# A two-block transformer kernel whose normalised input, x, constants and vectors lie 32 bytes nearer to the beginning of their SBUF partitions

### What does this kernel compute?

```python
def first_block(x, ...):
    for l in range(DEPTH):                       # DEPTH = 2, x is [1, 256, 1024]
        x = x + 0.5 * swiglu(rms_norm(x, ffn1_norm[l]), ffn1_w1[l], ffn1_w2[l])   # 1024 -> 2 * 2816 -> 1024
        x = x + hybrid_mixer(rms_norm(x, mix_norm[l]), ...)
        x = x + 0.5 * swiglu(rms_norm(x, ffn2_norm[l]), ffn2_w1[l], ffn2_w2[l])
    return rms_norm(x, final_norm)

def second_block(x, ...):
    for l in range(DEPTH):
        x = x + rms_norm_2(hybrid_mixer_2(rms_norm_2(x, attn_pre_norm[l]), ...), attn_post_norm[l])
        x = x + rms_norm_2(conv_ffn(rms_norm_2(x, ffn_pre_norm[l]), ...), ffn_post_norm[l])
    return x
```

### What does the change do?

The idle tensor ahead of `x` shrinks from 48 to 40 floats in each partition, and the idle tensor behind `sin2` grows from 24 to 32. All that is declared between them, `x`, `h_hi`, `h_lo`, `const`, `vec`, `scr`, `sq`, `acc`, `std`, `rinv`, `trig1`, `cos2` and `sin2`, starts 32 bytes earlier in each partition. `raw`, `w_hi` and `w_lo` ahead of them, and `hid_hi` and everything else behind them, stay where they were. No instruction is added, removed or put in another order.

```diff
         raw = sbuf("raw", [P, RAW_SLOTS, 16 * P])
         w_hi = sbuf("w_hi", [P, SPLIT_SLOTS, 16 * P], F32R)
         w_lo = sbuf("w_lo", [P, SPLIT_SLOTS, 16 * P], F32R)
-        sbuf("offset_h", [P, 48])
+        sbuf("offset_h", [P, 40])
         x = sbuf("x", [P, KT, T])
         h_hi = sbuf("h_hi", [P, KT, T], F32R)
         h_lo = sbuf("h_lo", [P, KT, T], F32R)
...
         cos2 = sbuf("cos2", [P, T])
         sin2 = sbuf("sin2", [P, T])
-        sbuf("offset_hid", [P, 24])
+        sbuf("offset_hid", [P, 32])
```

### What does the profiler show before the change?

One profiled execution on the slowest core, in us unless ns is written; L12 is line 12 of the kernel. 1 busy time (PEld: TensorE's weight loads), 2 busy tenths in 40 slices (PEclk: granted clock), 3 DMA queues, 4 the chain that ended last, 5 costly groups with the idle time before them and its releaser, 6 DMA issues.

```text
span 2025.1 us, 39527 instructions
## 1 busy us (share of the span) xinstructions
PE 1950.3 (96%) x15240; PEld 1848.8 (91%) x15240; DVE 1391.0 (69%) x2058; ACT 1162.3 (57%) x1847; POOL 142.8 (7%) x153
## 2 busy tenths in 40 slices
PE   7999999999999999999999999999899999898998
PEld 7999988999999999988999999876899998678997
DVE  5665798676655665788666656874699477748973
ACT  5444686564445444676565445765666458656753
POOL 1053100010000001100010001000200010002000
PEclk9999999999999999999999999997999999899999
DMA  5545444455555545443455545440255544304553
GB/s 215 207 170 190 156 151 136 153 188 197 196 169 197 205 171 198 163 151 125 157 182 208 194 158 175 167 146 21 103 189 184 197 144 158 124 24 145 207 170 120
DMA packets 53533, 329.80 MB, mean 163 GB/s; under 512 B 5936, under 2 KB 6704, under 8 KB 27952
## 3 DMA queue, kind: packets, MB, share of 16 engines
q1 hardware_dynamic: 53424, 328.34, 46.9%
HBM read 327.27 MB, written 1.05 MB: 162 GB/s over the span
## 4 chain that ended last, share of the span: by engine, by line
PE 66%; DVE 9%; issue 9%; ACT 6%; DMA 3%; DVEq 3%; POOLq 3%; POOL 1%; ACTq 0%; SPq 0%
PE bank L663 16%; PE bank L665 16%; PE bank L664 16%; PE bank L716 5%; DVE w_lo L642 4%; DMA raw<-in_w 3%; ACT w_hi L603 2%; PE bank L678 1%; PE bank L680 1%; PE bank L1657 1%; PE bank L687 1%; PE bank L1673 1%; PE bank L1651 1%; PE bank L1674 1%; PE bank L1675 1%
## 5 line engine op out<-in xcount | busy, mean ns | idle before, releaser
L642 DVE TENSOR_TENSOR w_lo<-raw,w_hi 128x2048 fp32r<-128x2048 f32 (+3 forms) x348 | 673.5, 1939 | 330.9 <-ACT w_hi L603 313.4
L663 PE MATMUL bank<-h_hi,w_hi 128*128 128x256 f32 x2704 | 766.4, 283 | 14.7 <-DVE w_lo L642 6.5
L665 PE MATMUL bank<-h_hi,w_lo 128*128 128x256 f32 x2704 | 754.4, 279 | 0.0
L664 PE MATMUL bank<-h_lo,w_hi 128*128 128x256 f32 x2704 | 754.3, 279 | 0.0
L603 ACT ACTIVATE w_hi<-raw 128x2048 fp32r<-128x2048 f32 (+2 forms) x346 | 561.8, 1626 | 161.9 <-DMA raw<-in_w 151.7
L663 PEld LDWEIGHTS bank<-h_hi,w_hi 128*128 128x128 f32 x2704 | 509.6, 188 | 19.8 <-issue 11.7
L665 PEld LDWEIGHTS bank<-h_hi,w_lo 128*128 128x128 f32 x2704 | 513.9, 190 | 0.0
L664 PEld LDWEIGHTS bank<-h_lo,w_hi 128*128 128x128 f32 x2704 | 509.8, 189 | 1.3
L665 PE MATMUL bank<-hid_hi,w_lo 128*128 128x256 f32 x1056 | 294.1, 279 | 0.0
L663 PE MATMUL bank<-hid_hi,w_hi 128*128 128x256 f32 x1056 | 294.1, 278 | 0.0
L664 PE MATMUL bank<-hid_lo,w_hi 128*128 128x256 f32 x1056 | 294.1, 278 | 0.0
(11 more groups left out here) (337 smaller groups left out, 2961.7 us busy)
## 6 DMA issues: line engine op xcount, KB each, us to landing
raw<-in_w SPq DMA_DIRECT2D x198, 1024.0 KB, 4.8
raw<-in_w SPq DMA_DIRECT2D x96, 704.0 KB, 4.1
raw<-in_w SPq DMA_DIRECT2D x52, 768.0 KB, 4.2
raw<-in_w SPq DMA_DIRECT2D x8, 512.0 KB, 3.8
raw<-in_w SPq DMA_DIRECT2D x4, 576.0 KB, 3.7
x<-in_x SPq DMA_DIRECT2D x1, 1024.0 KB, 4.9
out<-x SPq DMA_DIRECT2D x4, 256.0 KB, 2.4
const<-in_const SPq DMA_DIRECT2D x1, 548.0 KB, 4.9
```

Source lines behind the costliest of these rows:

```text
L642: dve.tensor_tensor(w_lo[:, s % SPLIT_SLOTS, 0:n], raw[:, s % RAW_SLOTS, 0:n], w_hi[:, s % SPLIT_SLOTS, 0:n].bitcast(F32), ALU.subtract).t ...
L663: pe.matmul(out, hi, x_hi, start=start, stop=False, skip_group_check=skip)
L664: pe.matmul(out, hi, x_lo, start=False, stop=False, skip_group_check=skip)
L665: return pe.matmul(out, lo, x_hi, start=False, stop=stop, skip_group_check=skip)
```

### How fast was the old version?

| | before |
|---|---|
| median of three runs | 2027.21 us |
| the profiled execution | 2026.92 us |
| its span in the profile | 2025.1 us |
| TensorE matmuls, busy | 1950.3 us (96%), 15240 of them |
| TensorE weight loads, busy | 1848.8 us (91%) |
| VectorE, busy | 1391.0 us (69%) |
| ScalarE, busy | 1162.3 us (57%) |
| granted TensorE clock, mean | 0.981 |

### What was expected?

The prediction took TensorE's distance between matmul starts to bound the kernel. 8112 input products at 4 ns more would add 32 us; some two thirds of that gave 2049 us, with a range of 2008 to 2090 us.

### What happened to the run time?

Run time went up by 0.83%.

The kernel became slower by a little under one per cent: 2041.01 us (six runs, 2038.11 to 2044.99) against 2029.59 us (six runs, 2014.77 to 2034.71), a ratio of 1.0083 with a 95% interval of 1.0045 to 1.012. The profiled execution took 2041.1 us, its span is 2039.3 us.

A forecast was written before the change was run, and what follows sets the result against it.

The forecast's parts named there:

- TensorE alone bounds the kernel: Where the change acts, TensorE is busy 199.90 and 199.48 of 200 us, so only the distance between matmul starts counts.
- slower reads of VectorE and ScalarE would be hidden: Both read x, scr and sq but idle for 31% and 43% of the span, hiding slower reads except between stages.
- the steps come at more than one speed at equal addresses: Products of 256 columns run at one of at least two speeds some 6 ns apart, so address alone doesn't decide.
- the address may take part through the relation of input and weights: After the change the moving input lies differently against the weights, which may alter its speed; the hidden values don't.
- the two long stretches that it compared: Two 200 us stretches of TensorE before the change: 1695 matmuls 118.0 ns apart, 1749 matmuls 114.3 ns apart.
- the size in the sum: 8112 products moving the input, at 120 ns instead of about 116, would add 8112 x 4 ns = 32 us.
- one row in which the weights are the moving operand: Profile row before the change where eight steps take 0.96 us, 120 ns each; 120 ns was the slow speed assumed.
- two thirds of that for the likeliest case: Some two thirds of the 32 us taken as likeliest, giving about 2049 us.
- The count: 3 x 2704 = 8112 products were taken to move the input.
- a slowing by over 1%: Whole-kernel outcome given chance 0.46, against 0.40 for within 1% and 0.14 for faster by over 1%.
- The other way out: New address suits the input products better, all at 114 ns or less: 16 to 24 us back, about 2007 us.

### Why the time came out as it did, and where the prediction stood

**The main cause.** The change brings the moving input 32 bytes nearer to the weights, from a distance of 64 bytes modulo 128 to one of 32. At the old distance back-to-back products of 256 fp32r columns start 113.3 or 117.8 ns apart, a mixture that had a mean of 115.41 ns in the profiled run; at the new one 117.3, 118.7 or 120.0 ns, mean 117.96 ns. TensorE, busy for 96% of the span, is the engine that sets the end, and 9360 products move the input, some 9010 of them back to back: 9010 x 2.55 ns = 23 us. In the trace the time of all 9360 grew by 21.6 us, and the rest of the kernel happened to take 7 us less, 14.2 us in all. Over six runs of each kernel the slowing is 0.83%, with a 95% interval of 0.45 to 1.2%.

That it is the moving input, and its relation to the weights, is shown by runs. With only `x` and the input moved, the kernel took 1.0064 times the time of before, and no group of 18 steps of the input ran at 113.3 ns; with the input left in place, `x` 32 bytes earlier and the other tensors 32 bytes later, 0.9951 times. Moved by 64 bytes instead of 32, to distance 0, it was slower still (1.01, nearly all steps at 118.7 ns). With the weights moved by 32 bytes, the hidden values, which stayed where they were, went from 113.3 or 117.8 ns to 117.3 ns without exception. With weights, input and all behind them moved by the same 32 bytes, the time was that of before: 1.0004 [0.9973, 1.0034]. By distance, over all these traces:

| distance modulo 128 | steps seen, ns | where |
|---|---|---|
| 64 bytes | 113.3, 117.8 | input of before, where all but the input moved and where everything moved together; hidden values of all kernels but one |
| 32 bytes | 117.3, 118.7, 120.0 | input after, and with x and the input alone moved; hidden values where the weights moved (117.3 only) |
| 0 bytes | 118.7, seldom 120.0 | input moved by 64 bytes; input moved 32 bytes down with the weights 32 bytes up |

The table holds for products that move the input or the hidden values. Those that move the weights past stationary `win_hi`, also 64 bytes modulo 128 apart, ran at 120 ns in two of four even runs before the change and at 113.4 ns in the other two, so the step of 120 ns isn't peculiar to the bad distances.

A distance of 96 bytes wasn't tried. That the distance counts modulo 128 is a reading and not shown: the good placings all lie at 192 bytes modulo 512 (each 128x128 block of weights and each tile of the moving operand begins a multiple of 512 bytes behind the start of its tensor), the others at 160, at 128 or, for the second half of the input alone, at 256, so that a longer period fits as well. Nor does any run show why the relation matters. TensorE loads the next weights from their tensor while it streams the moving operand (in the kernel after its weight loads are busy for 1866.8 and its products for 1967.7 of 2039.3 us), so a meeting of these two reads is the obvious guess, not tested; with `h_lo` alone at distance 0, however, all three steps of a triple grew and not just one, and at a distance of 32 the steps follow a cycle of five (115, 118, 117, 120, 117 ns) though the program repeats every three products, so that a plain conflict product by product isn't the whole story. ScalarE and VectorE also write to and read from the weights' tensors; whether they take part wasn't tried either.

**Point by point.**

- The prediction said that TensorE alone bounds the kernel and that slower reads of VectorE and ScalarE would be hidden. It held: VectorE is busy for 1391.0 us in both profiles, and moving its operands without the input cost nothing (0.9951 times the time of before).
- It said that the steps come at more than one speed at equal addresses, and that the address may take part through the relation of input and weights. Both held, though the two long stretches that it compared aren't of equal products: the first holds some 1056 of the input, 442 of the hidden values and 195 others, the second some 1125, 614 and 8. Within one kind the same two speeds show. The first half is what makes this case hard: at the good distance the two speeds still alternate from stretch to stretch, and in the profile of before a stretch of the input ran at 172 and another at 179 matmuls in 20 us.
- The step that failed is the size in the sum. It took 120 ns as the price, on the strength of one row in which the weights are the moving operand, and made 4 ns for each of 8112 products out of it, two thirds of that for the likeliest case. Products of that kind ran at 113.4 ns 8 us later in the same profile, and throughout in the profile after, with their addresses unchanged, so 120 ns was a passing step and no mark of a bad address. What the bad distance costs is 2.55 ns in the mean. The count was short as well, by the 1248 products of the input that stand at other lines than the three of `product`.
- That 22 us were forecast from the input and 21.6 us found is luck: the two thirds (2.7 ns a product) rested on no measured row, and the short count made up for the rest. The forecast of 2049 us lies above the measured 2041 us because everything else took 7 us less, 2.3 us of it by hidden values that drew the faster step more often. It also made a slowing by over 1% the likeliest outcome, and the measured 0.83% stays just inside 1%.
- The other way out, that the new address suits the products better, didn't occur: not one group of the input runs at 113.3 ns after the change.

The Trainium skill, in "TensorE: Matmul & The Clock Gate", section "Back-to-back issue gap", puts the gap of an isolated matmul at the high clock at N / 2.4 + 2.5 ns, which for 256 columns would be an estimate of 109 ns, and says that in a real kernel the spacing is set by weight load and matmul together. The traces fit the second statement: the shortest steady step here is 113.3 ns, and the steps change with where the weights lie. In "SBUF — State Buffer", section "SBUF: two separate sides", the Trainium skill says that TensorE's access never waits on another engine. No run here contradicts that, but steps that grow by 5.3 ns (113.3 to 118.7) through placement alone show that TensorE isn't equally fast wherever its operands lie.

### What carries over to other kernels?

Where TensorE is busy to the last nanosecond, count the matmuls in stretches of equal length at full granted clock: if the same kind of product runs at 179 in one and 172 in another, its step isn't given by its work, and placement is worth a trial. Move operands in steps of 32 bytes against the weights (no smaller step was tried here), judge each placing by the set of steps that occurs and not by one of them, and remember that resizing any tensor in between moves all that is declared behind it. Take many runs: one kernel's spread (2009 to 2037 us here for the kernel before, over three sets of runs) is larger than the effect.

### What did the runs show of the hardware that I hadn't expected?

- A steady stream of 256-column fp32r products with a new weight load for each has five mean steps, 113.3, 117.3, 117.8, 118.7 and 120.0 ns, all at granted clock 1.00, and one of 119.3 ns more where only one half of the input is misplaced. At the good distance a stream keeps its step for whole stages (1547 in a row at 117.8 ns, through both operands) and leaves it where TensorE waits or does another kind of product; where the two operands stand at different distances, it also changes with the operand.
- Which of the steps of its distance a stretch gets isn't fixed by program or addresses: `hid` has the same distance in the kernels before and after, and ran at 117.8 ns near 580 us in one and at 113.3 ns in the other. What decides remains open.
- One moving operand of three at a bad distance costs nearly as much as all: 118.32 ns in the mean with `h_lo` alone at distance 0, 118.71 ns with both halves there. The fast step came back only in stretches that don't move `h_lo` at all.
- Back-to-back products of plain fp32 with 256 columns and one `w_whole` block each start 216 ns apart (median) in every kernel here, whatever was moved.
